# Separate buffer rings for tiles and gathered rows, and v chunks set between the later tiles on TensorE

## What was changed

One order of transfers for each queue: SyncE loads all 128 tiles into a ring of 6 buffers, GpSimd gathers rows into a ring of 12 (16 for the first ones, four of them from the buffers of the early u rows; `rank` moves to make room), and behind u chunk 30 and v chunk 23 both use one ring of 33. TensorE takes the first 64 tiles in one go, then the second build with v chunks 16 and 17, then the last 64 tiles with one v chunk (its eight rows of TensorE) behind every tenth tile, then the rest. VectorE computes the indices of chunk 18 ahead of the first build, takes u chunks 16 to 18 and the indices of chunk 19 beside it, chunks 19 to 23 behind it, and u chunk 24 beside the second build (before: chunk 17 and chunk 23). The order of the last chunks changes a little, and the final sums wait on the counts of used tiles and rows themselves. Gathers, tiles, matmuls and vector operations are the same in number and shape.

```diff
@@ -198,8 +199,8 @@
         pick_a = cut(after, 2, PICK, HALF)
         rank_t = cut(after + 2 * PICK * HALF, 3 * TG, P)
         pick_j = [cut(skT_at + n * PICK * P, PICK, P) for n in range(2)]
-        rank = cut(layer_end, 2, TG * H * TOPK)
-        rank_u = cut(layer_end + 2 * TG * H * TOPK, 2, TG * H * TOPK).bitcast(U32)
+        rank = cut(after, 2, TG * H * TOPK)
+        rank_u = cut(after + 2 * TG * H * TOPK, 2, TG * H * TOPK).bitcast(U32)
         x2r = cut(tb, TG, D)
         ostage = cut(tb + TG * D, D)
@@ -465,28 +466,24 @@
         CHUNKS = NT * H
         EARLY = [("u", k) for k in range(EARLY_CHUNKS)]
-        SEQ = [("u", 16), ("u", 17)]
-        tiles = iter(range(NK))
-
-        def stream(n):
-            return [("d", next(tiles)) for _ in range(n)]
-
-        for m in range(18, 23):
-            SEQ += stream(12) + [("u", m)]
-        SEQ += stream(4) + [("b", 0), ("u", 23), ("v", 16), ("v", 17)]
-        for m in range(24, 29):
-            SEQ += [("u", m)] + stream(12) + [("v", m - 6)]
-        SEQ += [("v", 23), ("u", 29)] + stream(4) + [("v", k) for k in range(24, 27)]
-        SEQ += [("u", 30), ("v", 27), ("v", 28), ("u", 31), ("v", 29), ("v", 30), ("v", 31)]
+        FIRST_TILES = [("d", i) for i in range(HALF)]
+        LAST_TILES = [("d", i) for i in range(HALF, NK)]
+        BEFORE = [("u", k) for k in range(16, 24)]
+        BESIDE = [("b", 0), ("u", 24), ("v", 16), ("v", 17)]
+        LATER = [item for k in range(25, 31) for item in (("u", k), ("v", k - 7))]
+        LAST = [("v", 24), ("v", 25), ("v", 26), ("u", 31)] + [("v", k) for k in range(27, CHUNKS)]
+        SEQ = BEFORE + BESIDE + LATER + LAST
+        WITH_FIRST, WITH_SECOND = (16, 17, 18), (24,)
         WITH_BUILD = (16, 17)
         order_of_dmas, place = [], {}
-        for kind, k in EARLY + SEQ:
+        for kind, k in EARLY + FIRST_TILES + LAST_TILES + SEQ:
             place[kind, k] = len(order_of_dmas)
             order_of_dmas += [(kind, k, j) for j in range({"u": TOPK, "v": TOPK, "d": 1, "b": 0}[kind])]
         GATHERS = len(order_of_dmas)
         assert GATHERS == CHUNKS * TOPK + (CHUNKS - EARLY_CHUNKS) * TOPK + NK
         LATE = EARLY_CHUNKS * TOPK
-        OPEN = place["d", NK - 1] + 1
+        ROWS = LATE + NK
+        OPEN = place["v", 24]
@@ -499,15 +496,23 @@
                 v_at[k, j] = taken[on_vector(k, j)]
                 taken[on_vector(k, j)] += 1
-        first_ring = list(KEYS) + list(RING)
-        second_ring = list(OVER) + list(SCORES) + first_ring
+
+
+        tile_ring = list(RING)[:-2]
+        row_ring = list(KEYS) + list(RING)[-2:]
+        opening = list(KEYS) + list(range(4)) + list(RING)[-2:]
+        last_ring = list(OVER) + list(SCORES) + tile_ring + row_ring
         def buf(n):
             if n < LATE:
                 return n % EARLY_BUFS
+            if n < ROWS:
+                return tile_ring[(n - LATE) % len(tile_ring)]
+            if n < ROWS + len(opening):
+                return opening[n - ROWS]
             if n < OPEN:
-                return first_ring[(n - LATE) % len(first_ring)]
-            return second_ring[(n - OPEN) % len(second_ring)]
+                return row_ring[(n - ROWS - len(opening)) % len(row_ring)]
+            return last_ring[(n - OPEN) % len(last_ring)]
         uses, count_of, had, seen = {}, {}, {}, {}
         for n in range(GATHERS):
@@ -554,11 +559,10 @@
                     sp.wait_ge(x_in, 16 * (TG + 1))
                 sp.dma_start(slot(n), src).then_inc(w_landed[n % SLOTS], 16)
             table = a["peer_v_2"][0]
-            for n in range(LATE, GATHERS):
-                kind, i, _ = order_of_dmas[n]
-                if kind == "d":
-                    wait_buffer(sp, n)
-                    sp.dma_start(gathered[buf(n)], table[i * P:(i + 1) * P, :]).then_inc(tile_landed[buf(n)], 16)
+            for n in range(LATE, ROWS):
+                i = n - LATE
+                wait_buffer(sp, n)
+                sp.dma_start(gathered[buf(n)], table[i * P:(i + 1) * P, :]).then_inc(tile_landed[buf(n)], 16)
             sp.wait_ge(x2_sent, 16 * TG)
             sp.wait_ge(d_used, NK)
@@ -1039,7 +1043,7 @@
                             scaled(BUILDS + b + 1)
                         spread(BUILDS + b)
                 elif kind == "v" and m not in WITH_BUILD:
-                    if m == CHUNKS - LAG:
+                    if m == LAST[LAST.index(("u", CHUNKS - 1)) + 1][1]:
                         exp_soft(CHUNKS - 1)
                         gelu(CHUNKS - 1, CHUNKS)
@@ -1177,9 +1181,12 @@
                                                    rows_of_tile(t), ALU.mult, ALU.add).then_inc(vector_used, 1)
             def finish(t):
-                dve.wait_ge(acc_done, t + 1)
                 if t < TG:
+                    dve.wait_ge(d_used, NK)
                     dve.wait_ge(x2_back, 16 * TG)
+                else:
+                    dve.wait_ge(v_used, sum(not on_vector(k, j) for k in range(EARLY_CHUNKS, H * t + H)
+                                            for j in range(TOPK)))
                 mine = sum(on_vector(k, j) for k in range(EARLY_CHUNKS, H * t + H) for j in range(TOPK))
                 if t >= TG:
                     dve.wait_ge(vector_used, mine)
@@ -1208,35 +1215,35 @@
                 yield from tops_of(2 * H, 2 * H + 1)
                 while not dense_over[0]:
                     yield
-                k_top, k_w = 2 * H + 3, 2 * H
+                k_top, k_w = 2 * H + 4, 2 * H
+                first_rows = dots(16)
+                for _ in range(len(KEYS) + 4):
+                    next(first_rows)
+                yield from tops_of(18)
+                third_rows = dots(18)
+                between = chain(first_rows, dots(17), tops_of(19), third_rows)
+                for b in range(BUILDS):
+                    picks(b)
+                    next(between)
+                for _ in between:
+                    pass
                 for kind, k in SEQ:
                     if kind == "u":
-                        if k == 17:
-                            rows_, head = dots(k), tops_of(k + 1)
-                            for b in range(BUILDS):
-                                picks(b)
-                                if b < TOPK:
-                                    next(rows_)
-                                elif b % 2:
-                                    next(head, None)
-                            for _ in head:
-                                pass
-                        elif k != 23:
-                            if k > 17:
-                                for _ in range(3):
-                                    if k_top < CHUNKS and k_top < k + 5:
-                                        yield from tops_of(k_top)
-                                        k_top += 1
+                        if k not in WITH_FIRST + WITH_SECOND:
+                            for _ in range(3):
+                                if k_top < CHUNKS and k_top < k + 5:
+                                    yield from tops_of(k_top)
+                                    k_top += 1
                             yield from dots(k)
                         while k_w <= (CHUNKS - 1 if k == CHUNKS - 1 else k - LAG):
                             weigh(k_w)
                             k_w += 1
                     elif kind == "b":
-                        rows_ = dots(23)
+                        between = chain(*[dots(k_) for k_ in WITH_SECOND])
                         for b in range(BUILDS):
                             picks(BUILDS + b)
-                            if b < TOPK:
-                                next(rows_)
+                            for _ in range(2):
+                                next(between, None)
                     elif kind == "v" and k not in WITH_BUILD:
                         added(k)
                         if k in (26, 27, 28):
@@ -2116,9 +2123,6 @@
                         last = mm(sums_of(t)[:, e, :], dense_w[:, i % HALF, t, :],
                                   gathered[buf(n)][:, 512 * e:512 * e + 512], i == 0, i == NK - 1)
                 last.then_inc(d_used, 1)
-                if i == NK - 1:
-                    pe.wait_ge(d_used, NK)
-                    pe.sem_inc(acc_done, TG)
             def weighted(k):
                 t, c = divmod(k, H)
@@ -2137,23 +2141,24 @@
                         last = mm(sums_of(t)[:, e, :], diag[:, m % 4, :],
                                   gathered[buf(n)][:, 512 * e:512 * e + 512], row == 0, row == last_row)
                     last.then_inc(v_used, 1)
-                    if row == last_row:
-                        pe.wait_ge(v_used, m + 1)
-                        pe.sem_inc(acc_done, 1)
                     yield
             ranks()
             for b in range(BUILDS):
                 build(b)
-            for kind, k in SEQ:
-                if kind == "d":
-                    dense(k)
-                elif kind == "b":
```

(23 more changed lines are left out.)

## The computation

```python
def block(xt):                                  # 128 tokens
    q = (xt @ w_q).reshape(TOKEN_BLOCK, PEER_HEADS, 2, PEER_HALF_DIM)
    sc = jnp.einsum('thcd,chnd->thcn', q, sub_keys)
    top_s, top_i = lax.top_k(sc, 16)            # of 128, for both halves
    cand_s = top_s[:, :, 0, :, None] + top_s[:, :, 1, None, :]
    cand_i = top_i[:, :, 0, :, None] * 128 + top_i[:, :, 1, None, :]
    best_s, best_pos = lax.top_k(cand_s.reshape(TOKEN_BLOCK, 8, 256), 16)
    idx = jnp.take_along_axis(cand_i.reshape(TOKEN_BLOCK, 8, 256), best_pos, axis=-1)
    g = jax.nn.softmax(best_s, axis=-1)
    pre = jnp.einsum('td,thkd->thk', xt, u[idx])
    coef = g * jax.nn.gelu(pre, approximate=False)
    return jnp.einsum('thk,thkd->td', coef, v[idx])
# x = x + block(...), for 4 blocks of 128 tokens; u and v are 16384 x 1024
```

## Where the time went without the edit

| | us |
|---|---|
| median of 3 runs | 2436.73 (2421.6 to 2440.57) |
| the profiled execution's own time | 2435.17 |
| its span | 2433.4 |
| busy: TensorE / VectorE / ScalarE / GpSimd | 2059.8 / 1416.8 / 549.4 / 940.6 |
| DMA | 614.89 MB, mean 253 GB/s |

### One profiled run, no edit

The page is one execution under the profiler, slowest core; times in us unless marked ns, Lnnn a source line. Parts: engine busy times, 40 slices in busy tenths (PEclk is TensorE's granted clock), DMA queues, the critical chain, the costliest instruction groups (busy, mean ns, idle before and its releaser), DMA issues.

```text
span 2433.4 us, 22741 instructions
## 1 busy us (share of the span) xinstructions
PE 2059.8 (85%) x7874; PEld 1331.3 (55%) x7874; DVE 1416.8 (58%) x3213; ACT 549.4 (23%) x1524; POOL 940.6 (39%) x814
## 2 busy tenths in 40 slices
PE   6999999877699988877788799998898888886546
PEld 6777666566566664656576794443574333332212
DVE  0111134355878865789866779755557656445555
ACT  1111024312011111224321572000571111010111
POOL 2000000000335553657541503434373655566776
PEclk9999998789797888976898558999999999998779
DMA  5221333256676787988785706978687999999999
GB/s 155 104 104 69 121 143 138 78 208 216 207 277 210 251 318 267 383 301 286 271 302 208 293 4 209 351 292 330 220 273 258 370 349 365 339 362 390 357 385 345
DMA packets 190626, 614.89 MB, mean 253 GB/s; under 512 B 18096, under 2 KB 18096, under 8 KB 190512
## 3 DMA queue, kind: packets, MB, share of 16 engines
q0 software_dynamic: 111168, 403.64, 46.0%
q1 hardware_dynamic: 76400, 202.92, 22.5%
q10 hardware_dynamic: 2944, 6.89, 0.8%
HBM read 610.22 MB, written 3.15 MB: 252 GB/s over the span
## 4 chain that ended last, share of the span: by engine, by line
PE 60%; DVE 10%; POOL 9%; issue 9%; DMA 9%; ACT 2%; another core or an unknown queue 2%; ACTq 0%; SPq 0%; DVEq 0%; POOLq 0%
PE ps L1659 59%; POOL sb_arena L631 7%; DVE sb_arena L1147 3%; DMA sb_arena<-in_peer_u,sb_idx 2%; POOL sb_wring L631 2%; DMA sb_arena<-in_peer_v 2%; DMA sb_wring<-in_peer_v 1%; DMA sb_wring<-in_w_out 1%; DMA sb_gains<-in_norm_g 1%; DMA sb_wring<-in_peer_u,sb_idx 1%; DMA sb_wring<-in_peer_v,sb_idx 1%; DVE sb_arena L1599 1%; DMA sb_arena<-in_peer_v,sb_idx 1%; DMA sb_wring<-in_w_in 0%
## 5 line engine op out<-in xcount | busy, mean ns | idle before, releaser
L631 POOL DMA_INDIRECT sb_arena<-in_peer_u,sb_idx x405 | 523.1, 1292 | 1153.1 <-DVE sb_idx L1137 617.9
L1659 PE MATMUL ps<-sb_arena 128*128 128x64 f32 (+9 forms) x2576 | 654.0, 414 | 93.7 <-DMA sb_arena<-in_peer_v 39.7
L1659 PEld LDWEIGHTS ps<-sb_arena 128*128 128x128 f32 (+4 forms) x2576 | 437.5, 223 | 301.5 <-issue 211.3
L1659 PE MATMUL ps<-sb_arena,sb_wring 128*128 128x256 f32 (+2 forms) x2816 | 540.7, 354 | 45.7 <-issue 37.9
L1147 DVE CUSTOM_DVE_ANT_0 sb_arena<-sb_arena 128x1024 f32<-128x1024 f32 x405 | 480.8, 1221 | 105.9 <-DMA sb_arena<-in_peer_u,sb_idx 102.1
L1659 PEld LDWEIGHTS ps<-sb_arena,sb_wring 128*128 128x128 f32 x2816 | 473.2, 203 | 101.1 <-issue 44.4
L1659 PE MATMUL ps<-sb_wring,sb_arena 128*128 128x512 f32 (+3 forms) x1072 | 467.1, 594 | 53.3 <-DMA sb_wring<-in_peer_v 21.8
L1659 PEld LDWEIGHTS ps<-sb_wring,sb_arena 128*128 128x128 f32 (+1 forms) x1072 | 207.5, 196 | 301.4 <-issue 231.8
L631 POOL DMA_INDIRECT sb_arena<-in_peer_v,sb_idx x166 | 177.1, 1067 | 139.1 <-DVE sb_coef L1147 73.5
L1659 PE MATMUL ps<-sb_arena,sb_poolw 128*128 128x512 f32 (+1 forms) x388 | 181.8, 605 | 34.4 <-DMA sb_arena<-in_peer_v,sb_idx 28.3
L631 POOL DMA_INDIRECT sb_wring<-in_peer_u,sb_idx x107 | 132.2, 1235 | 113.6 <-PE ps L1659 89.5
(11 more groups left out here) (239 smaller groups left out, 1352.7 us busy)
## 6 DMA issues: line engine op xcount, KB each, us to landing
sb_wring<-in_w_in SPq DMA_DIRECT2D x52, 1024.0 KB, 7.4
sb_arena<-in_peer_v SPq DMA_DIRECT2D x70, 512.0 KB, 12.2
sb_wring<-in_peer_w_q SPq DMA_DIRECT2D x32, 1024.0 KB, 7.4
sb_wring<-in_peer_v SPq DMA_DIRECT2D x58, 512.0 KB, 11.7
sb_wring<-in_w_o SPq DMA_DIRECT2D x16, 1024.0 KB, 7.0
sb_wring<-in_w_out SPq DMA_DIRECT2D x8, 1024.0 KB
sb_arena<-in_peer_u,sb_idx POOLq DMA_INDIRECT x405
sb_arena<-in_x ACTq DMA_DIRECT2D x8, 512.0 KB, 8.0
```

What stands on the lines that cost most here:

```text
L631: nc.gpsimd.indirect_dma_start(gathered[buf(n)], None, table, bass.IndirectOffsetOnAxis(ap=idx[:, t, at_:at_ + 1], axis=0))\
L1659: return nc.tensor.matmul(o, l, r, start=start, stop=stop)
```

## Expected

Bytes were taken as the bound behind the second build: it ends near 1820 us, then 201 MB at 350 to 370 GB/s take 574 to 543 us, plus some 8 us of tail. Predicted 2388 us, range 2350 to 2428.

## Measured

The kernel now needs 2.9% less time.

| | before | after |
|---|---|---|
| median, us | 2435.61 (4 runs, 2421.6 to 2440.57) | 2366.11 (4 runs, 2352.93 to 2369.66) |
| span of the profiled execution | 2433.4 | 2360.9 |
| busy TensorE / VectorE / GpSimd | 2059.8 / 1416.8 / 940.6 | 2051.3 / 1414.3 / 946.8 |

The ratio is 0.9714, 95% interval [0.9657, 0.977]: 2.9% faster. Busy times are almost the same: what changed is how long the engines and the DMA waited.

A forecast was written before the change was run, and what follows sets the result against it.

The forecast's parts named there:

- The first 64 tiles take 222 us, since they no longer stand behind rows: First 64 tiles: no longer behind rows in one ring, they take about 222 us instead of some 235.
- The second build ends near 1820 us: End of the second build: near 1820 us instead of 1838, with u chunk 24 in it.
- the build itself would not change: Second build: its own length was expected to stay unchanged.
- The head start lands 13 transfers early and is worth 18 us: End of first build: about 51 rows and 6 tiles landed, not 32 and 12; 6.8 MB, 18 us at 370 GB/s.
- Behind the second build bytes set the time, at 350 to 370 GB/s: After the second build: 201 MB take 574 to 543 us, so the end is at 2363 to 2394 us.
- a DMA share of 0.96 at 351 GB/s: Behind the second build of the kernel before: DMA share of 0.96 to 1.01 taken to mean bytes set the time.
- TensorE is not the limit with ten tiles and eight rows: Second 64 tiles: ten tiles and eight v rows take 48 us of TensorE, against 59 us of DMA for 22 MB.
- The stall of the twelve-buffer ring: Second tiles: row ring holds v rows, gathers stall, six periods 15 us longer, about 2475 us; slower by over 1%: 0.11.

## Review

### Why the prediction was right, and where its reasons were not

The forecast was 2388 us, range 2350 to 2428; measured were 2366.11 us. The table has all runs by stage, in us; the stages are those of the profiled execution, the last column is the median of the runs. Rows are the gathers of GpSimd (sixteen of u or of v make a chunk), tiles the loads of SyncE. "Own rings" are six buffers for tiles and twelve for rows. "In blocks" is one ring of 18 buffers that twelve tiles (ten in the second half of the new order) and then one or two chunks of sixteen rows take by turns, as in the kernel before. "Woven" is the same ring with tiles and u rows taking turns. The order is that of the work on the engines.

| | starts | first 64 tiles | second build | second 64 tiles | last part | median |
|---|---|---|---|---|---|---|
| before | 1468.5 | 242.1 | 123.5 | 363.1 | 236.3 | 2435.61 |
| after: own rings, new order | 1466.8 | 222.2 | 129.7 | 336.1 | 206.1 | 2366.11 |
| own rings, old order | 1480.2 | 221.8 | 129.8 | 318.6 | 231.9 | 2377.22 |
| one ring in blocks, new order | 1457.5 | 241.1 | 121.6 | 363.1 | 207.6 | 2393.80 |
| own rings, new order, no head start | 1470.4 | 222.3 | 133.7 | 335.9 | 205.9 | 2374.97 |
| one ring woven, new order | 1468.7 | 230.7 | 113.1 | 343.0 | 206.8 | 2358.75 |
| one ring woven, old order | 1461.5 | 221.8 | 112.1 | 323.7 | 237.0 | 2359.25 |

The first tile starts at times that differ by up to 23 us between the runs, and how much of that the edits cause is not shown. Counted from that start to the end, the profiled execution took 964.9 us before, 894.2 us after and 894.5 us with the weave alone.

**The main cause is the block order in the shared ring, which the own rings took away.** With the order of work and the ring of 18 as before, and only tiles and u rows taking buffers in turn, the kernel took 2359.25 us: the whole gain, with neither own rings nor a new order. The other way round, the new order of work with one ring in blocks had tile stretches of 241 and 363 us, those of the kernel before.

How the blocks cost time can be read from the kernel before. In the first half of the tiles a block is twelve tiles and sixteen u rows; in a ring of 18 a transfer takes the buffer of the one 18 places ahead of it. So ten of the sixteen rows take buffers of tiles of the block just ahead, which TensorE frees one per 3.5 us, and the first two tiles of the next block take the buffers of the last two tiles of this one. The chain of waits of the kernel before shows that hand-over:

```profile
1554.84 1.73 PE ps L1659 x4
...
1556.58 6.63 DMA sb_wring<-in_peer_v
...
1563.26 7.13 PE ps L1659 x16
```

TensorE finishes the last tile of a block at 1556.57, SyncE may load the second tile of the next block at 1556.58, it lands 6.6 us later, and TensorE has one tile of 3.5 us to do in that time (the next block's first, for which it had itself waited 1.8 us). The gathers wait too. The waits of the kernel before from 1466 to 1690 us (engine, waited for, us in total, times, longest):

```profile
POOL sb_arena L631 <- PE ps L1659: 78.2, 30, 6.3
POOL sb_wring L631 <- PE ps L1659: 53.0, 20, 8.1
...
PE ps L1659 <- DMA sb_arena<-in_peer_v: 9.8, 6, 2.1
```

and of the kernel before with only the weave, from 1466 to 1690 us too:

```profile
POOL sb_wring L659 <- PE ps L1687: 15.7, 8, 3.2
...
POOL sb_arena L659 <- PE ps L1687: 8.8, 7, 2.5
```

GpSimd waited 131 us of 224 for TensorE to free a buffer, and 24.5 with the weave; in the kernel after, not at all. (With the weave and in the kernel after it waits there for VectorE instead, 54 and 45 us.) The DMA stood at 298 GB/s over the first tiles and reaches 349 (woven) or 369 (kernel after).

In the second half the hand-over is dearer. The first tile behind a v chunk takes the buffer of that chunk's last row on TensorE, so SyncE may load it only when TensorE has nothing else to do. The chain of the kernel before:

```profile
1900.19 7.85 DMA sb_wring<-in_peer_v
1908.09 57.41 PE ps L1659 x128
1965.51 7.22 DMA sb_arena<-in_peer_v
1972.78 57.49 PE ps L1659 x128
2030.29 7.58 DMA sb_wring<-in_peer_v
```

Each time TensorE waits for a whole load. From 1834 to 2197 us its waits for tiles were:

```profile
PE ps L1659 <- DMA sb_arena<-in_peer_v: 29.9, 5, 8.1
PE ps L1659 <- DMA sb_wring<-in_peer_v: 15.6, 2, 7.9
```

These are 45.5 us in seven waits. In the second 64 tiles of the kernel before with only the weave one such wait is left (6.7 us), in the kernel after none.

Point by point:

- *The first 64 tiles take 222 us, since they no longer stand behind rows.* Right in size: 222.2 us. The reason holds for rows that come in blocks: woven with the rows in one ring, the stretch took 221.8 us as well. The forecast took 235 for the time before; by the trace it was 242.1, so the gain there was 20 us and not 13.
- *The second build ends near 1820 us.* Right: 1818.6, but in part by luck, since the first tiles gave 7 us more than forecast and the build took back 6. That the build itself would not change was wrong: 129.7 us, 123.5 before, and 112 with the weave. In the trace TensorE waits 8.4 and 4.8 us for v rows at its start, and in the kernel before 8.1 us once. It shows with own rings and either order of work; that the ring of twelve rows is the reason was not tried by itself.
- *The head start lands 13 transfers early and is worth 18 us.* The lead came about as forecast, its worth did not. From 1300 to 1467 us, about the end of the first build, the changed kernel moved 208 GB/s and the kernel before 172, a lead of 6.0 MB where 6.8 were forecast, and at 1500 us it was 10.5 MB. But with VectorE's work around the first build put back as it was, the changed kernel took 2374.97 us, 9 us more, hardly clear of the spread. Beside the first tiles the DMA had room to catch up: from 1650 to 1700 us that run still loaded at 409 GB/s, where the kernel with the lead moved 311.
- *Behind the second build bytes set the time, at 350 to 370 GB/s: 201 MB, 543 to 574 us and a tail of 8.* The bytes were right (374 GB/s x 336 us and 382 x 206 make 204 MB); the rate was mis-sized, and this is the miss: 377 GB/s on average, and 542 us with the tail in it, where the forecast has 568 (from 1820 to 2388 us). The step that failed was to read a DMA share of 0.96 at 351 GB/s as a full DMA. Full is what the kernel after shows for 250 us on end: 1.03 at 409 to 410. The 351 held waits of the ring: with the weave alone, from 1950 to 2000 us too, it was 409. Nor is the average of the kernel after the limit: behind v chunk 23 GpSimd waited 24.2 us for TensorE, until just after the last tile, and the DMA fell to 310 GB/s from 2100 to 2150 us.
- *TensorE is not the limit with ten tiles and eight rows.* Right: 310 of 336 us busy. The stall of the twelve-buffer ring, 15 us in each of six periods and 2475 us in all, did not come: apart from the 24.2 us at the end of this stretch, GpSimd's waits for TensorE there were 22 us in all, the longest 6.5.

The new order of work brought little where the blocks were not in the way. With own rings, the old and the new order took 2377.22 and 2366.11 us, with intervals that overlap. Woven, the old and the new order took 2359.25 and 2358.75 us: what the last part loses, 30 us, comes back in the tile stretches. Only in the ring with blocks did it help clearly (2393.80 us against 2432.36 of the kernel before on that chip): the tile stretches stayed as they were, and the chunk that it moves into the second build is one less for the last part.

The Trainium skill, page "DMA: Bandwidth & Descriptors", section "Where 436 GB/s comes from", gives 435 GB/s as the ceiling of a core's 16 ports and 358 as the limit of the memory for one core, and says that the second binds for loads from memory. Here the measurement decides: one core alone loads at 409 to 410 GB/s, above the second and below the first.

### What to carry to other kernels

When two streams of different pace share a ring of buffers, look at which transfer each one's buffer came from: a block of one stream nearly as long as the ring makes the other stream wait at the first one's pace, and then the first wait for a load. Weaving the streams finely in the same ring, or a ring for each, takes that away; here the weave alone gave 2.9%, rings of their own 2.5% alone and 2.9% with the new order of work, with intervals that overlap. And before calling a stretch bound by bytes, look for the flat top of the DMA's rate elsewhere in the trace: 0.96 of the share at 351 GB/s was not it.

### What was not expected of the hardware

Gathers of 4 KB rows and plain loads together run flat at 409 to 410 GB/s in the kernel after, beside tiles (five windows in a row from 1850 to 2100 us) as in the gathers alone (2300 to 2350 us). And a tile's load got quicker on a busier DMA: from issue to landing its median was 13.2 us from 1500 to 1690 us in the kernel before, at about 320 GB/s, and 6.7 us in the kernel after, at up to 409; it is 9.1 us with the weave alone. Why a load in a block lands so late was not tried. A likely part of it is that SyncE issues loads of a block together, ten from 1556.96 to 1563.91 us in the kernel before: as an estimate, ten loads of 0.52 MB take 12.8 us at 409 GB/s, whereas the kernel after issues one at a time as TensorE frees a buffer.
